# Two down passes: all products of a chunk's rounded parts first, then those of its lower parts

### What does this kernel compute?

```python
def peer_ffn(h, w_query, sub_keys, expert_u, expert_v):
    ...
        act = jax.nn.gelu(jnp.einsum('cd,chkd->chk', hc, expert_u[idx]))
        return jnp.einsum('chk,chkd->cd', gate * act, expert_v[idx])
```

### What was edited?

In each chunk PE took, quarter by quarter, four products of hi and then four of lo, and counted the quarter in mm_done. Now it takes the four hi products of both quarters, and then, quarter by quarter, the four lo products with the count behind them. Products, operands, waits and counts are the same in number.

```diff
@@ def f(c, k, start, stop, again=False):
             for r in range(2):
                 pe.wait_ge(hi_done, 2 * C0 + 2 * c + r + 2 * RAW + 1)
-                a, b = hi[(2 * k + r) % SPLIT], lo[(2 * k + r) % SPLIT]
+                a = hi[(2 * k + r) % SPLIT]
                 for j in range(QT):
                     ...
                     pe.matmul(ps[:, bank(QT * r + j), 0:2 * TD], a[:, j], whl[k % 2][:].rearrange("p a n -> p (a n)"),
                               start=start, stop=False, skip_group_check=True)
+            for r in range(2):
+                b = lo[(2 * k + r) % SPLIT]
                 pe.wait_ge(lo_done, 2 * C0 + 2 * c + r + 2 * RAW + 1)
                 for j in range(QT):
                     m = pe.matmul(ps[:, bank(QT * r + j), 0:TD], b[:, j], whl[k % 2][:, 0], start=False, stop=stop,
                                   skip_group_check=True)
                 m.then_inc(mm_done, 1)
```

### What did one profiled run look like?

One profiled execution on the slowest core, in us unless ns is written; L12 is line 12 of the kernel. 1 busy time (PEld: TensorE's weight loads), 2 busy tenths in 40 slices (PEclk: granted clock), 3 DMA queues, 4 the chain that ended last, 5 costly groups with the idle time before them and its releaser, 6 DMA issues.

```text
span 2296.2 us, 58192 instructions
## 1 busy us (share of the span) xinstructions
PE 2243.6 (98%) x16784; PEld 2164.6 (94%) x16784; DVE 1786.7 (78%) x3363; ACT 1314.9 (57%) x2485; POOL 278.9 (12%) x338
## 2 busy tenths in 40 slices
PE   9999989999999999999999999999899999999997
PEld 8999889998999999999999999999799999999996
DVE  8775489888767667887878888886588888877777
ACT  6445355557455444444457777775455555555565
POOL 0321100002011000000000000001611112111110
PEclk9999999999999999999999999999999999999999
DMA  6887544445556556666656665556799998787874
GB/s 229 287 292 250 197 126 158 141 139 196 183 182 210 166 186 203 197 209 204 198 178 215 189 188 186 186 187 214 216 310 301 315 312 309 248 261 249 259 256 150
DMA packets 266521, 498.39 MB, mean 217 GB/s; under 512 B 32240, under 2 KB 55096, under 8 KB 266304
## 3 DMA queue, kind: packets, MB, share of 16 engines
q1 hardware_dynamic: 244256, 425.44, 58.9%
q0 software_dynamic: 22176, 71.89, 8.3%
HBM read 472.10 MB, written 25.11 MB: 217 GB/s over the span
## 4 chain that ended last, share of the span: by engine, by line
PE 72%; POOL 2%; DVE 1%; issue 1%; ACT 1%; DMA 0%; DVEq 0%; POOLq 0%; ACTq 0%
PE ps L2072 18%; PE ps L311 15%; PE ps L314 15%; PE ps L310 15%; PE ps L2076 9%; POOL gu L1633 1%; PE ps L2047 1%; PE ps L1343 0%; DMA u_spill<-ust 0%; ACT hi L293 0%; DVE x L2024 0%; PE ps L2090 0%; DVE x L1968 0%; DVE yc L1385 0%; DMA gu<-u_spill,gidx 0%
## 5 line engine op out<-in xcount | busy, mean ns | idle before, releaser
L298 DVE TENSOR_TENSOR lo<-raw,hi 128x512 fp32r<-128x512 f32 x1504 | 1019.5, 693 | 329.5 <-ACT hi L293 280.5
L293 ACT CAST hi<-raw 128x512 fp32r<-128x512 f32 x1504 | 921.7, 618 | 526.7 <-PE ps L314 425.5
L310 PE MATMUL ps<-h_hi,hi 128*128 128x264 f32 (+1 forms) x3200 | 821.7, 286 | 6.4 <-DVE h_lo L907 3.5
L311 PE MATMUL ps<-h_lo,hi 128*128 128x264 f32 (+1 forms) x3200 | 819.4, 286 | 0.0
L310 PEld LDWEIGHTS ps<-h_hi,hi 128*128 128x128 f32 x3200 | 602.3, 188 | 14.3 <-issue 7.9
L311 PEld LDWEIGHTS ps<-h_lo,hi 128*128 128x128 f32 x3200 | 602.2, 188 | 0.0
L314 PE MATMUL ps<-h_hi,lo 128*128 128x264 f32 (+1 forms) x3200 | 524.0, 285 | 9.9 <-DVE lo L298 9.8
L2072 PE MATMUL ps<-whl,hi 128*128 128x464 f32 x2048 | 517.2, 374 | 13.6 <-DVE whl L1916 11.7
L314 PEld LDWEIGHTS ps<-h_hi,lo 128*128 128x128 f32 x3200 | 444.0, 188 | 13.1 <-DVE lo L298 13.1
L2072 PEld LDWEIGHTS ps<-whl,hi 128*128 128x128 f32 x2048 | 348.3, 190 | 37.1 <-issue 14.5
L2076 PEld LDWEIGHTS ps<-whl,lo 128*128 128x128 f32 x2048 | 307.0, 190 | 22.5
(11 more groups left out here) (306 smaller groups left out, 1946.6 us busy)
## 6 DMA issues: line engine op xcount, KB each, us to landing
raw<-u_tiles SPq DMA_DIRECT2D x512, 256.0 KB, 3.0
raw<-expert_v SPq DMA_DIRECT2D x512, 256.0 KB, 5.5
raw<-weights SPq DMA_DIRECT2D x480, 256.0 KB, 3.0
u_spill<-ust POOLq DMA_DIRECT2D x128, 132.0 KB, 3.3
urg<-u_spill SPq DMA_DIRECT2D x32, 464.0 KB, 5.8
qb<-q_spill POOLq DMA_DIRECT2D x8, 512.0 KB, 6.7
x<-xT SPq DMA_DIRECT2D x4, 560.0 KB, 6.8
kvT<-qkv SPq DMA_DIRECT2D x1, 2240.0 KB, 10.9
```

The costliest lines, as they stand in the source:

```text
L293: nc.scalar.copy(hi[k % SPLIT][:], raw_quarter(k)).then_inc(hi_done, 1)
L298: nc.vector.tensor_tensor(lo[k % SPLIT][:], raw_quarter(k), hi[k % SPLIT][:].bitcast(F32), ALU.subtract).then_inc(lo_done, 1)
L310: pe.matmul(out, a, rhs[0][:, first + j, 0:n], start=start and j == 0, stop=False)
L311: pe.matmul(out, a, rhs[1][:, first + j, 0:n], start=False, stop=False)
```

### How long did it take before?

| what | value |
|---|---|
| time, median of 3 runs (range) | 2297.49 us (2291.94 to 2299.03) |
| profiled execution: its time, its span | 2297.87 us, 2296.2 us |
| PE busy over the span | 2243.6 us (98%) |
| DVE, ACT busy over the span | 1786.7 us (78%), 1314.9 us (57%) |
| the passes: first and last L2072 product | 1599.6 to 2276.3 us |
| 1700 to 1900 us: PE, DVE, ACT busy; DMA share | 200.00, 172.68, 119.18 us; 0.93 to 0.94 |
| 2100 to 2200 us: PE, DVE, ACT busy; DMA share | 100.00, 76.30, 59.45 us; 0.80 |
| L2072 product 464 columns, L2076 product 232 columns | 374 ns, 273 ns (ends modelled, they overlap) |
| L293 hi, L298 lo, L1665 and L1916 parts of W | 618, 693, 387, 398 ns |
| L1911 product by up part, L1922 row addition | 1119, 1278 ns |
| granted clock over 1700 to 2280 us | 1.00 |

### What happened to the run time?

Change in run time: +1.0%.

The kernel became slower: 2321.40 us (median of 4 runs, 2318.60 to 2325.24) against 2298.26 us for the kernel before (2291.94 to 2301.97), a ratio of 1.0105 with a 95% interval of 1.0078 to 1.0132. The profiled execution took 2321.69 us, with a span of 2320.0 us.

The account below looks back on a forecast made before the run. PE was taken to bound the two down passes. Losses of 6.5 us (second pass), 9 us (first pass) and 1.5 us (pass ends) summed to 17 us, giving 2314 us, range 2300 to 2327 us.

Parts of the forecast that it names:

- PE is the bound, and its order alone wins or costs nothing: Both down passes: PE busy for all of most stretches, about 2.57 us a chunk; order alone should win nothing.
- The release comes 0.83 us later, and the chain behind it with it: First quarter's buffers, both down passes: freed after twelve products instead of eight, four long products or 0.83 us later.
- The slack is 0.71 us: Second pass, chunk with a row addition: lower part of the weights ends 0.71 us before PE's load.
- The signal from DVE to PE takes 0.07 us: End of the chain behind the release: about 0.07 us for the signal, on top of the 0.83 us delay.
- about 0.2 us per row addition in the second pass: Second pass, one chunk in four: PE waits about 0.2 us, 32 times, 6.5 us in all.
- The first pass loses about 0.3 us per pair of chunks with extra work, some 30 pairs, 9 us: First pass: up-part product chunk and row-addition chunk behind it miss by about 0.15 us each; some 30 times 0.3, 9 us.
- Chunks without extra work do not wait: Both down passes: chunks without a row addition or up-part product keep over 0.7 us of slack.
- The ends of the passes: Each end of a pass: first two banks released 0.8 us later, together 1 to 2 us, 1.5 in the sum.
- DVE's order might give way, and the kernel stay at 2299 us: Strongest opposing case: DVE's order yields, the 0.15 to 0.2 us misses vanish, only pass ends cost; within 0.3% had chance 0.24.
- The predicted 17 us: Whole kernel: summed loss of 6.5 us second pass, 9 first pass and 1.5 pass ends; slower by over 0.3%, chance 0.72.

### Why was the prediction right, and where its sizes were off?

The main cause: in each chunk of 16 products the change put four more long products of PE (464 columns) ahead of the count that frees the first quarter's buffers, and this count came 0.85 us later. It starts a chain over ACT and DVE whose last link is the lower part of the weights of the chunk after next, and in chunks where DVE also adds gathered rows the chain had only 0.5 to 0.7 us to spare. With the old order of products and only the count moved to where the change puts it, the kernel took 2317.55 us against 2297.40 us for the kernel before. With the new order and the rounded buffers released as soon as PE has taken them, it took 2299.27 us, a ratio of 1.0008 (0.9997 to 1.0018). The order of the products costs next to nothing by itself; the release does.

- **PE is the bound, and its order alone wins or costs nothing.** Right. Chunks without a wait take 2.57 us in both orders, with the granted clock at 1.00.

- **The release comes 0.83 us later, and the chain behind it with it.** Right. It was sized from four long products. In chunks of the same kind ACT's rounding of the freed quarter moved from 1.48 to 2.33 us after the chunk's start, DVE's start on it from 2.22 to 3.07, and the lower part of the weights from 4.03 to 4.87.

- **The slack is 0.71 us.** That holds for every second row addition only. In the others DVE starts 0.12 us after ACT's end instead of 0.03, and the slack is 0.62 us, in the kernel before as well. What sets this gap stays open; that the two kinds take turns is plain in the trace.

- **The signal from DVE to PE takes 0.07 us.** Too small by half. No row was named for it. The kernel after shows 0.15 us from the end of the lower part of the weights to PE's load. With the measured terms the two kinds come to 0.85 and 0.15 less 0.71, or 0.29 us, and to 0.85 and 0.15 less 0.62, or 0.38 us; PE lost 0.28 and 0.37. Slack and signal were the mis-sized terms: about 0.2 us per row addition in the second pass was forecast, and 10.1 us came of it instead of 6.5.

- **The first pass loses about 0.3 us per pair of chunks with extra work, some 30 pairs, 9 us.** The size was right, the count was not, and that the sum came near the 10.3 us measured is in part luck. There were 22 such pairs: the chunk with the product by the up part grew from 2.57 to 2.67 or 2.77 us, and the one with the row addition behind it to about 2.73. The last ten row additions of the pass stand closer, mostly in every second chunk, and cost 0.3 us each without a partner.

- **Chunks without extra work do not wait.** Right, but the list of extra work was short. Two late reductions on DVE in the second pass, of 2.2 to 2.3 us each, cost 0.9 us before and 2.4 us after, 1.5 us that the sum lacked. There the slack was used up before the change, and nearly the whole delay of 0.85 us came through each time. The ends of the passes cost 1.1 us between the passes and 0.7 us at the tail, as forecast with 1 to 2 us.

- **DVE's order might give way, and the kernel stay at 2299 us.** It did not. But with the old order and the release moved by only 0.43 us the kernel took 2298.04 us, with 0.19 us of slack left behind the row additions where the signal takes 0.15. The cost is not a rate per delayed microsecond; it begins where the slack ends. The predicted 17 us and the measured 23.1 us (2321.40 less 2298.26) differ by the sizes above.

DVE's extra operation is a needed part of the cause, not a bystander. With the row additions cut to one column of 1024 and everything else as after the change, the kernel took 2304.79 us, and the second pass's losses outside the two late reductions fell from 10.1 to 0.4 us.

The Trainium skill, "Perfetto Trace Analysis", section "Optimization Strategy", reads a gap that repeats on the saturated engine as a possible lack of buffers. The trace agrees in kind: PE's gap repeats every fourth chunk in the second pass and it hangs on four buffers. Here it went without another buffer, once ACT's rounding no longer waited for the products of the lower part: the kernel took 2299.27 us with the same four. More buffers were not tried.

### What carries over to other kernels?

Before reordering products on a saturated engine, look for the counts that move with it. Here a count that came 0.43 us later cost nothing measurable over the whole, and one that came 0.85 us later cost 1%. For each count, write down who waits for it and what the last link of that chain has to spare in the worst chunk, the one where an in-order engine has extra work ahead of that link. Read more than one such chunk: here two neighbouring ones had 0.62 and 0.71 us to spare. If a count has to move, split it: a buffer whose last reader is early can be freed by a count of its own, ahead of one that shares its number.

### What did the runs show of the hardware?

- A wait adds more than operation times: 0.15 us from the end of DVE's operation to PE's load (2157.92 to 2158.07), and 0.03 to 0.12 us from ACT's end to DVE's start (2147.81 to 2147.85 in one chunk before the change, 2137.53 to 2137.65 in the chunk four before it). Against a slack of 0.62 to 0.71 us, such tenths were the difference between 0.2 us lost per row addition and 0.28 or 0.37.

- The products followed each other at about 0.21 us for 464 columns and 0.11 us for 232, in runs of four and in runs of eight alike (eight of each in 2.57 us). The Trainium skill, "TensorE: Matmul & The Clock Gate", section "Back-to-back issue gap", gives 131 ns per product for 512 columns as a sustained rate with a weight load for each. No run here came near it, with fp32r operands: four starts of 464 columns took 0.83 us from 2145.72 to 2146.55. For these products the measurement decides.

- A 23 us loss moved PE's busy share over the span by nothing that the page shows, 98% in both. The number of products started in 100 us, 625 against 602 and 606, was the reading that found it; the weight loads' busy time fell too, from 93.2 us to 91.1 to 91.4.

- Early in the first pass PE stood still for some 10 us (10.1 us of idle time ahead of its load in the second of the two kernels named here) while DVE waited for gathered values. Behind that wait the granted clock read 0.50, the lower level of 1.2 GHz, for another 4.5 us in the kernel before and 7.0 us in the new order with the rounded buffers released early. An estimate from these lengths at half speed is 1.2 us more of PE's time, and the chunk behind the wait took 1.2 us longer than the even pace. Before two kernels are compared to a microsecond, such stretches have to be set apart.
